# Picking the first expert ahead of the others and issuing its gather first

**Profiler page.** The page is one execution under the profiler, slowest core; times in us unless marked ns, Lnnn a source line. Parts: engine busy times, 40 slices in busy tenths (PEclk is TensorE's granted clock), DMA queues, the critical chain, the costliest instruction groups (busy, mean ns, idle before and its releaser), DMA issues.

```text
span 983.9 us, 9803 instructions; the slowest of 8 cores (970.3 to 983.9 us)
## 1 busy us (share of the span) xinstructions
PE 548.1 (56%) x2836; PEld 432.5 (44%) x2836; DVE 671.7 (68%) x964; ACT 262.3 (27%) x491; POOL 230.1 (23%) x180
## 2 busy tenths in 40 slices
PE   4788869999999998999996970000000000000004
PEld 3577658888777776788872750000000000000001
DVE  4889844655545546649784455897798779977866
ACT  1677634433433435420000221210011001100000
POOL 2355540000000000017561011351114111415410
PEclk9999999999999999999997995555555555555556
DMA  8646358554445336559459779999999999999994
GB/s 208 161 140 181 125 157 234 176 170 153 141 135 170 102 113 180 163 171 352 162 172 334 272 248 335 335 345 338 345 347 337 345 338 344 333 350 345 343 341 156
DMA packets 40969, 238.55 MB, mean 242 GB/s; under 512 B 5449, under 2 KB 10889, under 8 KB 28628
## 3 DMA queue, kind: packets, MB, share of 16 engines
q0 software_dynamic: 9968, 134.22, 39.6%
q1 hardware_dynamic: 30948, 103.70, 33.3%
HBM read 227.95 MB, written 9.96 MB: 242 GB/s over the span
## 4 chain that ended last, share of the span: by engine, by line
DMA 32%; PE 13%; DVE 6%; issue 4%; ACT 0%; DVEq 0%; POOL 0%; POOLq 0%; ACTq 0%
DMA expert_pair_work<-peer_uv,picks 15%; DMA expert_pair_w_out<-peer_uv,picks 7%; DMA expert_pair_x<-peer_uv,picks 6%; PE banks L767 4%; DMA expert_pair_v<-peer_uv,picks 3%; PE banks L1333 3%; DVE expert_sums L1994 3%; PE banks L1515 1%; PE banks L1688 1%; PE banks L272 0%; DVE products L1361 0%; PE banks L2029 0%; PE banks L2024 0%; PE banks L1611 0%; PE banks L1439 0%
## 5 line engine op out<-in xcount | busy, mean ns | idle before, releaser
L272 PE MATMUL banks<-ones_sb 128*128 128x128 f32 x122 | 17.8, 308 | 325.0 <-DVE expert_sums L1994 323.3
L272 PEld LDWEIGHTS banks<-ones_sb 128*128 128x128 f32 x122 | 16.7, 220 | 328.0 <-issue 328.0
L147 DVE TENSOR_TENSOR in_w_split<-raw_weights,in_w_split 128x1024 fp32r<-128x1024 f32 x86 | 101.8, 1222 | 39.8 <-ACT in_w_split L141 39.6
L323 PE MATMUL banks<-h0T_split,in_w_split 128*128 128x512 f32 (+1 forms) x320 | 121.4, 379 | 11.1 <-DVE in_w_split L147 9.3
L325 PE MATMUL banks<-h0T_split,in_w_split 128*128 128x512 f32 (+1 forms) x320 | 120.8, 378 | 0.0
L324 PE MATMUL banks<-h0T_split,in_w_split 128*128 128x512 f32 (+1 forms) x320 | 120.8, 377 | 0.0
L141 ACT ACTIVATE in_w_split<-raw_weights 128x1024 fp32r<-128x1024 f32 x88 | 89.2, 1053 | 38.1 <-DMA raw_weights<-w_in 31.8
L1380 POOL TENSOR_TENSOR products<-products,imaginary_part 128x512 f32<-128x512 f32 x15 | 19.1, 1272 | 317.1 <-DVE products L1361 317.1
L1944 DVE SCALAR_TENSOR_TENSOR expert_pair_work<-expert_pair_work,h 128x2048 f32<-128x2048 f32 x27 | 61.9, 2291 | 36.2 <-DMA expert_pair_work<-peer_uv,picks 36.2
L1968 ACT ACTIVATE expert_weights<-expert_dots 128x1 f32<-128x1 f32 x60 | 12.2, 203 | 273.2 <-DVE expert_pair_work L1944 126.8
L323 PEld LDWEIGHTS banks<-h0T_split,in_w_split 128*128 128x128 f32 x320 | 61.1, 191 | 24.4 <-issue 13.8
(11 more groups left out here) (304 smaller groups left out, 1197.6 us busy)
## 6 DMA issues: line engine op xcount, KB each, us to landing
raw_weights<-w_in SPq DMA_DIRECT2D x88, 512.0 KB, 5.1
spectra<-spectrum_piece SPq DMA_DIRECT2D x16, 512.0 KB, 3.3
filter_spectrum<-spectra SPq DMA_DIRECT2D x16, 512.0 KB, 6.0
h<-x SPq DMA_DIRECT2D x4, 1024.0 KB, 13.8
w_out_rows<-w_out SPq DMA_DIRECT2D x4, 1024.0 KB, 12.1
wq_in_Y<-peer_wq SPq DMA_DIRECT2D x4, 1024.0 KB, 10.5
wq_in_w_out<-peer_wq SPq DMA_DIRECT2D x4, 1024.0 KB, 16.3
w_pairs<-f_w SPq DMA_DIRECT2D x8, 256.0 KB, 7.6
```

Source lines behind the costliest of these rows:

```text
L147: engine.tensor_tensor(self.part(i, 1), self.raw[:, i % RAW, :], self.part(i, 0).bitcast(F32), ALU.subtract).then_inc(self.lo_ready[i % 2], 1)
L272: pe.matmul(bank[:, 0:P], ones[:, :], ones[:, :], start=True, stop=True)
L323: pe.matmul(out, hi, xs[:, 0, k, 0:cols], start=k == 0, stop=False)
```

**Timings so far.**

- Time, median: 987.39 us (lowest 986.99)
- The profiled execution's own time: 985.43 us
- Its span on the slowest core, core 1: 983.9 us (the eight cores: 970.3 to 983.9)
- VectorE busy: 671.7 us, 68%
- TensorE busy: 548.1 us, 56%
- GpSimd busy: 230.1 us, 23%
- DMA, all queues: 238.55 MB, 242 GB/s over the span

**Task.**

```python
def peer(h, wq, subkeys, U, V):
    q = (hf @ wq).reshape(T, PEER_HEADS, PEER_QDIM).astype(jnp.float32)
    q1, q2 = q[..., :PEER_QHALF], q[..., PEER_QHALF:]
    s1 = jnp.einsum('thd,kd->thk', q1, subkeys[0])
    s2 = jnp.einsum('thd,kd->thk', q2, subkeys[1])
    v1, i1 = lax.top_k(s1, PEER_TOPK)
    v2, i2 = lax.top_k(s2, PEER_TOPK)
    cand = (v1[..., :, None] + v2[..., None, :]).reshape(T, PEER_HEADS, PEER_TOPK * PEER_TOPK)
    sc, ci = lax.top_k(cand, PEER_TOPK)
    e = (jnp.take_along_axis(i1, ci // PEER_TOPK, -1) * N_KEYS
         + jnp.take_along_axis(i2, ci % PEER_TOPK, -1))
    g = jax.nn.softmax(sc, axis=-1)
    ...
        a = jnp.einsum('tkd,td->tk', U[e_], h_).astype(jnp.float32)
        w = (g_ * jax.nn.gelu(a, approximate=False)).astype(V.dtype)
        return jnp.einsum('tk,tkd->td', w, V[e_])
```

**Change tried.** Behind the first `best8` of head 0, VectorE now waits for the indices, casts the best index of each side into two columns of `part_f`, makes expert number 128 x side 0 + side 1 from them, writes it to column 0 of `picks` and counts a new semaphore, `first_picked`. Gather 0 waits for that; gather 1 takes over the wait for the first eight picks. `expert_rows` of head 0 leaves column 0 alone. All else, the later heads included, stays as it is.

```diff
--- before.py
+++ after.py
@@ -1661,6 +1661,7 @@
         self.topped = s.sem("softmax_max_ready")
         self.exps = s.sem("softmax_exp_ready")
         self.picked = s.sem("picks_ready")
+        self.first_picked = s.sem("first_pick_ready")
         self.gated = s.sem("gates_ready")
 
     def load(self, sp, a):
@@ -1771,7 +1772,10 @@
         dve.wait_ge(self.scores_kept, g + 1)
         sides = ([self.S[:, g, x, :] for x in range(2)], [best[:, g, x, :] for x in range(2)],
                  [best_i[:, g, x, :] for x in range(2)])
-        self.best8(dve, link, *sides)
+        last = self.best8(dve, link, *sides)
+        if g == 0:
+            link(last)
+            self.first_pick(dve, link)
         self.next8(dve, link, *sides)
         dve.tensor_copy(best_f[:, g, :, :], best_i[:, g, :, :])
         link(dve.tensor_tensor(self.cand[:, :].rearrange("p (a b) -> p a b", a=TOPK),
@@ -1791,6 +1795,14 @@
         dve.tensor_scalar(self.minus_max[:, g:g + 1], self.top[:, g, 0:1], -1.0, None, ALU.mult
                           ).then_inc(self.topped, 1)
 
+    def first_pick(self, dve, link):
+
+
+        first = self.part_f[:, :, 0]
+        link(dve.tensor_copy(first, self.best_i[:, 0, :, 0]))
+        dve.scalar_tensor_tensor(self.picks[:, 0:1], self.part_f[:, 0, 0:1], float(NKEYS), self.part_f[:, 1, 0:1],
+                                 ALU.mult, ALU.add).then_inc(self.first_picked, 1)
+
     def expert_rows(self, dve, link, g, at):
 
         n = at.stop - at.start
@@ -1808,8 +1820,9 @@
                                      best_f[:, g, side, :].unsqueeze(1).to_broadcast(rows), ALU.mult)
         link(last)
         link(dve.tensor_reduce(self.rows[:, :, at], same[:, :, at, :], AX_X, ALU.add))
-        picks = self.picks[:, g * TOPK + at.start:g * TOPK + at.stop]
-        dve.scalar_tensor_tensor(picks, self.rows[:, 0, at], float(NKEYS), self.rows[:, 1, at], ALU.mult, ALU.add
+        to = slice(max(at.start, 1), at.stop) if g == 0 else at
+        picks = self.picks[:, g * TOPK + to.start:g * TOPK + to.stop]
+        dve.scalar_tensor_tensor(picks, self.rows[:, 0, to], float(NKEYS), self.rows[:, 1, to], ALU.mult, ALU.add
                                  ).then_inc(self.picked, n // 8)
         dve.wait_ge(self.picked, 2 * g + at.stop // 8)
 
@@ -1895,7 +1908,9 @@
 
     def gather_pair(self, pool, a, n):
         self.slot_free(pool, n)
-        if n in (0, 8):
+        if n == 0:
+            pool.wait_ge(self.routing.first_picked, 1)
+        elif n in (1, 8):
             pool.wait_ge(self.routing.picked, n // 8 + 1)
         elif n % TOPK == 0:
             pool.wait_ge(self.routing.picked, 2 * (n // TOPK + 1))
```

**Estimate beforehand.** The expert stage was taken as bound by DMA streaming: its first byte plus its bytes. Starting gather 0 5.72 us earlier gives 5.6 or 5.3, less 0.1; taking 5.3, 987.39 becomes 982.1 us, range 979.4 to 986.2.

**After the run.** New time over old: 0.993, so faster.

The changed kernel takes 981.38 us (median; 979.42 the lowest) where the kernel before took 987.39, a ratio of 0.993 with a 95% interval of 0.9907 to 0.9954: less than 2%, and still plainly a gain. The profiled execution took 981.96 us.

The account below looks back on a forecast made before the run.

Parts of the forecast that it names:

- Work behind the pick: On VectorE, slots 1 to 15 come 0.55 us later from added instructions, 0.82 with the late index cast.
- The 0.27 for the cast: First head's index cast on VectorE, due at 564.11, would start only behind GpSimd's gather issue, at 564.38: 0.27 us late.
- the lock: VectorE and GpSimd share an SBUF port pair exclusively; holding gather 0's issue would cost up to 1.06 us: 983.7, chance 0.12.
- Gather 1: Its issue on GpSimd comes at 569.63, ahead of its 570.20 before, no longer queued behind gather 0.
- The stream hardly runs dry: Between the first two gathers: gather 0 through at 572.1, the next one's first bytes at 572.2.
- a hole at 572: Sign of being wrong: a DMA gap between the first two gathers, where a share near 1 in 566 to 572 was expected.
- The cover: Wait for a landing before the first dot hides the 0.82 us of later picks; the dot starts at 575.7, 5 sooner.
- The ring of four: Rival: four slots make gather 4 wait for pair 0's sum; stream stands 3.3 us, 2.0 gained, 985.4, chance 0.13.
- VectorE paces: Rival: VectorE limits the expert stage, early bytes wait in their slot, only 0.82 us is added: 988.2, chance 0.06.
- The neighbour: Cores 0 and 1 trade DMA rate; core 0 ends 0.6 us less early, core 1 loses 0.1.
- The sum: Core 1's end moves 5.6 or 5.3 us earlier, less 0.1; 5.3 taken, so 987.39 becomes 982.1.
- the second slow start: If the stream nearly runs dry before gather 1, the 0.3 us start-up loss is paid again: 5.3 instead of 5.6.

Follow-up runs that it names:

- e6: Changed kernel with the second expert also picked ahead and gathers 0 and 1 issued ahead of the others; 5.8 us below the kernel before, ratio 0.9927 to 0.9964.
- after_again: The changed kernel unaltered, run once more as a base for further runs; 6.6 us below the kernel before, ratio 0.9885 to 0.9965.

**Why the prediction was right, and where it missed.**

- *What bounds the stage, and what the start is worth.* Right in the main. Two doses of the shift, 2.2 and 3.9 us, bring what their start says (2.3 and 4.1 us by the cores), the whole one, 5.7, falls short (5.2), by the hole as it seems, and other bytes put into the gap bring at least what they are worth; the added work alone brings nothing.
- *The issue of gather 0.* 5.72 earlier predicted, 5.74 measured, with the same 0.92 behind the pick. The issue took 1.11, as taken from the earlier trace rows; nothing held it.
- *Work behind the pick.* The added instructions: 0.55 predicted, 0.54 measured. The 0.27 for the cast missed: "behind the issue it begins at 564.38, 0.27 late". The cast followed its producer (566.07 + 0.29 to 566.46 on core 1) by 0.10 or 0.11 on all eight cores, while the issue was still under way. The step failed in reading one late cast as a rule that a cast starts only behind an issue, and as agreeing with the lock: in e6, where a cast is held, it starts on time and only its end is put off to the issue's end, and nothing behind it is late. Why the cast of the earlier trace rows began late stays open; its bracket names its own producer.
- *Gather 1.* Predicted 569.63 - 561.62 = 8.01 behind the best eight, measured 7.60: the 0.27, and a lag of 0.79 behind its picks instead of 0.92.
- *"The stream hardly runs dry."* Missed, and a hole at 572 was one of the prediction's own signs of being wrong. I took gather 0's first bytes 2.6 behind its issue; on core 1 they came after 1.6. The rate was as taken, 339 against 342, so it was through earlier by that lag and left a hole of about 1 us. In after the five cores with the short lag are those with the hole, and the three with the long one have none: the shorter lag and the hole are the same microsecond, seen at its two ends. What the sum goes by is when gather 1's bytes start, 10.2 behind the best eight (predicted 10.6), with one gather less to follow.
- *The cover.* The first dot starts straight behind the gates at 577.71, 13.73 behind the best eight (14.1 predicted), where it had waited 5.87 us for its landing. The added 0.54 lies in that cover.
- *The ring of four.* Not seen as a loss. Gather 4 is issued 24.1 us behind the best eight (25.4 predicted, 29.7 before), as dot 1 comes 18.8 behind it instead of 24.4.
- *VectorE paces.* No: the waits view of VectorE, 574 to 960 us, still has 33.8 us on one tile, against 36.2 in the earlier trace rows, and 9.6 on another, against 9.2.

```profile
DVE expert_pair_work L1959 <- DMA expert_pair_work<-peer_uv,picks: 33.8, 19, 3.9
...
DVE expert_pair_v L1959 <- DMA expert_pair_v<-peer_uv,picks: 9.6, 5, 3.6
```

- *The neighbour.* Missed in size. The step had core 0 gain 0.6 us less than core 1 and core 1 lose 0.1. Counted from the best eight, core 1 ends 6.5 us sooner (422.3 to 415.8) and core 0 only 3.0 (416.7 to 413.7), a mean of 4.8. It looks as if what one of a pair gains the other lost, by the trade in the earlier trace rows, but that is argued: no run here takes it apart.
- *The sum.* 5.3 predicted; 5.2 by the spans from the best eight, 5.2 by the cores' mean in after_again; by the slowest core, which the forecast was for, 6.0 by the first medians, 6.9 by the first ratio (0.993) and 6.6 in after_again. Its own terms, with the second slow start and less the 0.1, give 5.2. With gather 1's bytes at the measured 10.2, they give 571.4 - 561.62 = 9.8, and 9.8 + 0.3 + 6.13 - 10.2 = 6.0, less 0.3 and 0.1: 5.6. The sum was worked out on core 1, which ended 6.5 sooner; that 5.3 meets the mean of the eight cores so closely is partly luck.

**What to carry to other kernels.**

Where a stage streams at its limit from the first byte to the last, look for the stretch ahead of it in which no bytes move: what was sent there, an early transfer or someone else's loads, was gained here in full or nearly so, as long as no hole opened behind it, and a transfer's issue needs only the one value that it uses, not the batch that it was computed with. Measure such a change from a mark inside the stage and as a mean over the cores, since the arrival at the stage differs by several microseconds from one execution to the next. A hold between two engines that is seen once in a trace is a row, not a price: look where the held instruction would have ended before adding it to the sum.

**What was not expected of the hardware.**

- Four loads of 256 KB, moved from the gathers' stream to the gap ahead of it, saved 4.0 to 4.6 us where their bytes are worth 3.1; the surplus shows later, with nothing but gathers in the queues, and its cause is open.
- One gather of 2.1 MB alone keeps a core's DMA queues busy: a share of 0.95 and 339 GB/s over its six microseconds, near the 343 of mid-stage.
- The first packet of a gather into empty queues began 1.8 us behind the start of its issue on some cores and 2.8 to 3.2 behind on others, in before and in after alike.
- A cast of 0.18 us that falls into the issue of a gather took 0.34 to 0.40 and ended with the issue, and the next instruction was not late.
